# An encoder layer on eight cores: the meta scores and the first pair's scores of the attention as two steps between up-projection groups

## The edit

In the list, the step "B" becomes two entries: "B", which keeps the meta scores, and "S", which makes the first pair's scores, exponentials and mask. Both take a slot of their own, so two up-projection groups stand between them, and each "P" comes one slot later. In a stage with 12 pairs the 14 slots are then all used, the last behind group 30. For stage 0 the two follow each other directly.

```diff
--- before.py
+++ after.py
@@ -1194,7 +1194,7 @@
             mix = [("U", f) for f in range(4)]
             todo = []
             if st + 1 < NS:
-                todo = [("B", 0)] + [("P", j) for j in range(len(pairs[st + 1]))]
+                todo = [("B", 0), ("S", 0)] + [("P", j) for j in range(len(pairs[st + 1]))]
             for f in range(4, 32):
                 mix.append(("U", f))
                 if f % 2 == 0 and todo:
@@ -1202,7 +1202,7 @@
             assert not todo
             return mix
 
-        first_mix = [("B", 0)] + [("P", j) for j in range(len(pairs[0]))]
+        first_mix = [("B", 0), ("S", 0)] + [("P", j) for j in range(len(pairs[0]))]
         mixes = [mix_of(st) for st in range(NS)]
 
         def stat(k, t, c):
@@ -1248,6 +1248,8 @@
                             ins = e.matmul(b.tile[qb * 32:(qb + 1) * 32, :], lhsT=kmP[:, :], rhs=qT[:, qb, :],
                                            start=True, stop=True)
                         ins.then_inc(b.full, 1)
+                        return
+                    if what == "S":
                         scores(st, 0)
                         return
                     if j + 1 < len(pairs[st]):
@@ -1488,6 +1490,7 @@
                         if st:
                             filled(e, ("n", st - 1, 3, 1))
                         e.activation(out=ptm[:, :], in_=b.tile[:, :], func=AF.Exp, scale=0.125).then_inc(b.free, 1)
+                    elif what == "S":
                         exponentials(st, 0)
                     elif j + 1 < len(pairs[st]):
                         exponentials(st, j + 1)
@@ -1563,7 +1566,7 @@
 
                 def attention(st, what, j):
 
-                    if what == "B" or not pairs[st][j][4]:
+                    if what != "P" or not pairs[st][j][4]:
                         return
                     qb = pairs[st][j][0]
 
@@ -1633,9 +1636,9 @@
                         e.tensor_tensor(out=p_, in0=p_, in1=mk, op=ALU.mult).then_inc(S_mask.sem, 1)
 
                 def attention(st, what, j):
-                    if what == "B":
+                    if what == "S":
                         mask(st, 0)
-                    elif j + 1 < len(pairs[st]):
+                    elif what == "P" and j + 1 < len(pairs[st]):
                         mask(st, j + 1)
 
                 def load_late(k):
```

## What the kernel has to compute

```python
def window_attention(q, k, v, sink):   # band of three 128-blocks + 16 meta keys + a sink per head
    s_band = einsum(qb, kb) * scale; s_band = where(mask, s_band, NEG_INF)
    s_meta = einsum(qb, k_meta) * scale
    p = softmax(concatenate([sink_l, s_meta, s_band]))
    return einsum(p_meta, v_meta) + einsum(p_band, vb)

def mixer_block(h, ...):
    a = window_attention(q, k, v, sink) @ w_attn_out
    f = fourier_mix(u) @ w_fourier
    return (gates[..., :D] * a + gates[..., D:] * f) @ w_out

def sq_relu_mlp(h, norm_g, w_up, w_down):
    return square(relu(rms_norm(h, norm_g) @ w_up)) @ w_down

h = h + mixer_block(h, ...)
h = h + sq_relu_mlp(h, ...)
return rms_norm(h, norm_final_g)[:, N_META:]
```

## Where the time went without the edit

| | before |
|---|---|
| median of three runs | 3034.74 us |
| the profiled execution | 3032.14 us, span 3030.6 us on the slowest core (core 4) |
| spans of the cores | 3014.0 to 3030.6 us |
| mean granted TensorE clock | 0.953 to 0.957 |
| TensorE matmul busy | 2693.0 us, 89% |
| VectorE, ScalarE, GpSimd busy | 44%, 35%, 20% |
| weight loads on the sync queue | 192 of up-projection and 192 of down-projection, 512 KB each, 3.2 and 3.3 us to landing |

### One profiled run, no edit

How to read it: one execution, slowest core, us unless ns; L and a number is a source line. 1 busy time by engine, 2 the same in 40 slices (tenths; PEclk the granted TensorE clock), 3 DMA queues, 4 the chain that set the end, 5 groups by cost and what they waited for, 6 DMA issues and landing times.

```text
span 3030.6 us, 49221 instructions; the slowest of 8 cores (3014.0 to 3030.6 us)
## 1 busy us (share of the span) xinstructions
PE 2693.0 (89%) x16118; PEld 1350.3 (45%) x16357; DVE 1344.3 (44%) x1906; ACT 1072.0 (35%) x2109; POOL 601.3 (20%) x700
## 2 busy tenths in 40 slices
PE   5777767754679999999999999999999999999998
PEld 3444446433234444444444444444444444444453
DVE  3655544433435362444625345263353624446242
ACT  3656544433232341413424143241322414234131
POOL 2343233532411120201202012120111201112000
PEclk9999988976689999999999999999999999999999
DMA  7676789696974434343352443423434243433523
GB/s 198 212 216 198 248 247 234 166 211 184 168 151 138 140 105 151 106 142 120 125 177 75 131 132 131 159 91 133 127 134 149 98 153 111 139 125 119 160 84 118
DMA packets 162914, 455.14 MB, mean 150 GB/s; under 512 B 34965, under 2 KB 55725, under 8 KB 161907
## 3 DMA queue, kind: packets, MB, share of 16 engines
q1 hardware_dynamic: 142303, 381.14, 39.1%
q0 software_dynamic: 17200, 59.13, 9.6%
q10 hardware_dynamic: 3168, 11.72, 1.0%
HBM read 400.03 MB, written 96.72 MB: 164 GB/s over the span
## 4 chain that ended last, share of the span: by engine, by line
PE 67%; SPq 2%; issue 2%; DVE 1%; ACT 1%; POOL 1%; DMA 0%; another core or an unknown queue 0%; DVEq 0%; ACTq 0%; POOLq 0%
PE ps L1373 22%; PE ps L1359 19%; PE ps L1311 10%; PE ps L1342 3%; PE ps L1320 2%; PE ps L1325 2%; PE ps L1267 2%; SPq L1404 2%; PE ps L1240 2%; PE ps L1294 1%; PE ps L1334 1%; DVE xn L1549 1%; PE ps L1260 1%; ACT L1490 0%; POOL sb L1633 0%
## 5 line engine op out<-in xcount | busy, mean ns | idle before, releaser
L1373 PE MATMUL ps<-sb,sb 128*128 128x512 bf16 x3000 | 661.2, 379 | 4.2
L1359 PE MATMUL ps<-sb,sb 128*128 128x512 bf16 x2688 | 616.2, 384 | 5.8 <-DMA sb<-wup_bf 5.8
L1373 PEld LDWEIGHTS ps<-sb,sb 128*128 128x128 bf16 x3072 | 299.7, 98 | 365.6 <-issue 5.9
L1359 PEld LDWEIGHTS ps<-sb,sb 128*128 128x128 bf16 x2688 | 264.2, 99 | 329.1 <-issue 23.5
L1562 DVE TENSOR_TENSOR sb<-ps,sb 128x512 f32<-128x512 f32 x192 | 131.2, 689 | 614.8 <-PE ps L1373 567.1
L1613 DVE TENSOR_TENSOR sb<-sb 128x512 bf16<-128x512 f32 x384 | 258.6, 702 | 301.2 <-ACT sb L1532 298.5
L1532 ACT ACTIVATE sb<-ps 128x512 f32<-128x512 f32 x384 | 225.4, 598 | 431.8 <-PE ps L1359 400.6
L1311 PE MATMUL ps<-sb,sb 128*128 128x512 bf16 x1536 | 349.2, 381 | 0.0
L1633 POOL TENSOR_TENSOR sb<-sb,sb 128x512 bf16<-128x512 bf16 x184 | 210.7, 1165 | 677.3 <-ACT sb L1481 677.3
L1659 POOL TENSOR_TENSOR mT<-sb,sb 128x512 bf16<-128x512 f32 x96 | 121.2, 1263 | 1104.3 <-DVE sb L1596 1104.3
L1469 ACT ACTIVATE xn<-sb 128x1024 bf16<-128x1024 f32 x48 | 50.1, 1045 | 636.0 <-DVE sb L1562 636.0
(11 more groups left out here) (128 smaller groups left out, 2722.5 us busy)
## 6 DMA issues: line engine op xcount, KB each, us to landing
sb<-wup_bf SPq DMA_DIRECT2D x192, 512.0 KB, 3.2
sb<-wdn_bf SPq DMA_DIRECT2D x192, 512.0 KB, 3.3
sb<-xsr SPq DMA_DIRECT2D x81, 512.0 KB, 5.0
sb<-xp SPq DMA_DIRECT2D x64, 512.0 KB, 8.0
yp<-sb SPq DMA_DIRECT2D x32, 512.0 KB, 3.8
xnT_scr<-sb SPq DMA_DIRECT2D x48, 256.0 KB, 6.7
sb<-xnT_scr SPq DMA_DIRECT2D x12, 1024.0 KB, 14.2
us<-u_s SPq DMA_DIRECT2D x19, 432.0 KB
```

Source lines behind the costliest of these rows:

```text
L1359: ins = e.matmul(b.tile[:, :], lhsT=wups[j % 3][:, kt, (f % 2) * 128:(f % 2 + 1) * 128], rhs=xnT[st % 2][:, :, kt, :], start=(kt == 0), st ...
L1373: ins = e.matmul(b.tile[:, :], lhsT=actT[:, i * 4 + f, t * 128:(t + 1) * 128], rhs=wdns[j % 4][:, f, :], start=(i == 0 and f == 0), stop=( ...
```

## A guess before measuring

TensorE was taken to bound the kernel where the change acts. From 3034.7 us, 22.7 us of bank waits went and 1.5 us for matmul changes was added: 3013.5 us, between 3008 and 3021.

## Timing with the edit

Change in run time: -1.1%.

| | before | after |
|---|---|---|
| median of all four runs | 3040.39 us | 3005.57 us |
| three runs without the longest: median, range | 3034.74 us (3033.4 to 3046.04) | 3005.54 us (3004.99 to 3005.61) |
| ratio | | 0.9893, 95% interval 0.9868 to 0.9918 |
| profiled execution, span of its slowest core | 3032.14 us, 3030.6 us | 3005.54 us, 3004.0 us |
| spans of all cores | 3014.0 to 3030.6 us | 2990.9 to 3004.0 us |

Some executions of either kernel were disturbed and longer, with a lower granted clock on one die (3442.3 us before and 3437.62 us after here), and the first row alone counts them in. By the ratio the change takes 32 us off, with 25 to 40 us as its interval; by the medians of the three runs it takes 29, by the two profiled spans 27.

What follows compares the result with a forecast made beforehand.

Steps and rivals of the forecast that it cites:

- The wait for the bank: First attention step beside the up-projection: TensorE's wait behind the meta exponential, 2.07 us in each of 11 stages, saves 22.7 us.
- The extra change of matmul form: Each stage: one more change from full-height to score matmuls costs 0.1 to 0.2 us, 1 to 2 us in all.
- Eleven stages counted: Of twelve waits the first stays, with nothing between its two steps; 11 x 2.07 = 22.7 us go, all from the path.
- The later pairs and the masks: Beside the projections: pairs one slot later cost little; GpSimd's masks still fit ahead of the first pair's value matmuls.
- the case against it: Later last pair delays squares and relus at the down-projection's banks: about 2 us in 11 stages, 3036 us; no separate chance.

## Review

### Why the kernel became faster, and by more than was predicted

**Main cause.** In the kernel before, the first attention step of each stage took three score tiles from two PSUM banks, so that head 1's score matmul waited until ScalarE had loaded its table (1.28 us) and done the meta exponential (0.60 us): TensorE idled 2.15 us. With two up-projection groups between meta scores and first pair, the wait is gone. From the third meta scores to the end, in which there are ten such steps, the kernel took 1956.7 us before and 1924.6 us after. These 32.1 us fall into two parts. Ten times 2.42 us, 24.2 us, are the wait itself and what hangs on it; the other 7.9 us are TensorE's clock, which in 4 or 5 of the ten stages of each core had fallen behind the idle time, to a granted 0.54 in the stage read. With useless matmuls laid into the idle time, so that the wait kept its end but TensorE was busy, the same stretch took 1948.8 us: the 7.9 us alone.

**The wait for the bank, and that it lies on the path: right.** The prediction took the wait at 2.07 us (the mean of 12) and let it count in full. A stage of twelve pairs with no clock drop became 2.5 us shorter, 184.0 to 181.5 us. With the table load moved ahead of the groups, the wait shrank to 0.73 us and a stage took 182.5 us; with only the later pairs shifted by a slot, the wait stayed and the stretch from the third meta scores took 1955.7 us, beside 1956.7.

**The clock: the term that was missing.** The sum held no cost of idle time beyond the idle time. This is the step that failed, and the main reason why 3013.5 us were forecast, with 3008 to 3021 us as the range, where 3005.57 us were measured: the drops cost 7.9 us. The sign was in the trace: in one stage sixteen matmuls behind the wait took 5.31 us at a granted clock of 0.54, in the next 3.63 us at 1.00. The prediction had read only the second one in detail. With a wait of 0.73 us, or with the wait filled with matmuls, no stage of the stretch dropped. The Trainium skill, "TensorE: Matmul & The Clock Gate", Part 1, says that the gate passes TensorE's clock at half or at full rate by how busy the engine has lately been. The granted clocks of 0.54 and 1.00 agree with the two rates, and the filled wait, in which the clock stayed at 1.00, with the rest.

The forecast less 7.9 us is 3005.6 us, the time measured, but that is luck. In the ten stages the other terms of the sum gave 10 x 2.07 less 10 x 0.14, 19.3 us, and 24.2 us came. Of the 4.9 us more, 0.8 are the wait, which was 2.15 us in these ten stages, and about 4 are the score matmuls, told in the next paragraph. They were set off by the eleventh stage and by the preparation, as told below, and by the scatter of the kernel before, whose three runs lie between 3033.4 and 3046.04 us.

**The extra change of matmul form: the loss was sized rightly, a larger gain beside it was not counted.** The change from full-height matmuls to score matmuls was put at 0.1 to 0.2 us lost in each stage. From the start of the meta scores to the next group it took 3.17 us before (1259.28 to 1262.45):

```profile
1259.28 0.40 PE L1248 MATMUL ps<-sb,sb 128*32 128x512 bf16 x4
...
1259.61 0.39 PE L1240 MATMUL ps<-sb,sb 64*128 64x512 bf16 x1
...
1262.15 0.37 PE L1240 MATMUL ps<-sb,sb 64*128 64x512 bf16 x1 [2.15 <-ACT sb L1490]
...
1262.45 3.63 PE L1359 MATMUL ps<-sb,sb 128*128 128x512 bf16 x16
```

After, meta scores and score pair take 0.34 and 0.32 us, and 0.11 us is lost between the groups and the pair (1255.80 to 1259.36, less 3.45): 0.77 us together, so 2.40 us are saved, 0.25 more than the wait. The two heads' score matmuls, which the wait had pulled apart, took 0.39 and 0.30 us before and now take 0.32 us as a pair. That made ten times 0.25 us of gain where 1 to 2 us of loss had been put.

**Eleven stages counted, ten paid.** The prediction let the wait count in eleven stages. In stage 0's up-projection it went too (1.65 us on core 4), but the next weight block did not come sooner: TensorE's wait for it grew from 5.8 to 10.7 us, and the group behind it began at 893.1 us before and 892.7 us after, though the meta scores had begun 2.6 us earlier. The sync queue, which fetches it, waited there for the conversion of the down-projection weights, 12.1 us before and 7.6 us after. The DMA engines were busy all the time from 885 to 890 us in both traces (share 1.00, 331 and 330 GB/s), so transfers and not TensorE set the pace there. This and the scatter of the preparation, whose parts no run here separates, took back part of the gain: the span of the slowest core fell by 27 us, the stretch behind the third meta scores by 32.

**The later pairs and the masks: right.** The prediction held that each later pair can stand one slot later, the last behind group 30, at no cost; the case against it was 2 us lost in each stage. With the pairs shifted and nothing else changed, the stretch from the third meta scores took 1955.7 us against 1956.7, so neither cost nor gain shows. In the stage read after the change, the masks end at 1263.1 us and are needed at 1264.00. That is what the distance is for: with a third bank for the meta scores in place of the distance, TensorE waited 1.15 us for the first pair's second mask, the kernel took 3013.8 us, and the same stretch 1932.9 us against 1924.6.

**The table load.** The Trainium skill, "ScalarE: Activation LUTs", "What ACT_TABLE_LOAD costs", gives about 1283 ns for the load itself, and the trace has 1.28 us. The same section of the Trainium skill adds a drain of about 1380 ns. In this trace the load began 0.01 us after the relu's end (1260.10 to 1260.11), and the exponential 0.02 us after the load's (1261.39 to 1261.41). With the load moved away the wait fell from 2.15 to 0.73 us, by 1.42 us, so here no such drain is on the path, and the measurement decides.

### What to carry to other kernels

When three tiles in a row come from a ring of two banks, ask what the release of the first one waits for on the other engine: here it was a table load that no row of TensorE names. Put independent groups between the producer steps rather than only adding a bank, since the followers on the other engines (exponentials, masks) then also get their time; here that was 8.3 us over the stretch. And look at the matmuls behind a wait in all stages, not in one: here an idle time of 2.15 us cost another 1.4 to 1.7 us in clock in about half of the stages.

### What the runs showed of the hardware that was not expected

- The same idle time of 2.15 us in front of the same work left the granted clock at 1.00 in about half of the stages and took it down, to 0.54 in the stage read, in the others. With the table load moved ahead of the groups (0.73 us idle) and with the filled wait (0.32 us) it fell in none of the 80 steps looked at in each (ten on each of eight cores). What chooses the stage in which it drops was not tested.
- Useless matmuls made the kernel faster: eight of 128x512 in each of 11 stages, ratio 0.9957, 7.9 us over the ten steps of the stretch.
- Two score matmuls of 64 rows each, in different halves of the array, take 0.32 us back to back on the chain, against 0.43 us for two value products of 128 rows (1264.00 to 1264.43 on core 4 after). The two groups behind such a pair take 3.56 us instead of 3.45, so the 0.11 us comes back at the change to full-height matmuls.
